# An expert stage with stacked high and low rows, two-pass gate/up products, and the rounded down weights made by GpSimd

## What was changed

Each expert's block has 64 token rows in place of 80. The transposed rows' high and rest parts stand side by side in one tile of 128 columns (`xs2`), so that one matmul gives rows 0 to 63 of PSUM from the high part and rows 64 to 127 from the rest; gate/up takes 16 matmuls, eight with `gu_hi` and eight with `gu_lo`. ScalarE copies the 128x512 product to SBUF (`gs`), and four float32 matmuls against `fold` (two identities of 64 stacked) add the two halves and transpose in one go, which replaces `turn_hidden`. Silu then works on the transposed hidden; VectorE multiplies twice (to float32 and to float32r) and subtracts for the rest. `dn_hi` has two buffers and is made by GpSimd (`down_top`), between the gather and the scatter; ScalarE no longer makes it. The halves in which `gu` is split go by the contraction index, not by gate and up.

An expert with more than 64 tokens gets further blocks. One such extra block always runs (65 steps in place of 64), its expert number read from a table that VectorE computes; up to 14 more run only if there are so many. The table takes some 35 small VectorE operations in the routing, and one more product; the slot table in device memory that was there for over 80 rows is gone. The embedding product `pp` is stored to device memory before the experts and read back behind them. Two quarters of `wpg` are split within the last expert step and two behind it, all by ScalarE and VectorE.

```diff
-CAP = 80
-NBLK = (S + CAP - 1) // CAP
-SLOTS = NBLK * CAP * NE
+CAP = 64
+EX = 1
+NX = 16
+NS = NE + EX
+BLOCKS = 960
...
-        dn_hi = at("dn_hi", 120, [P, 2, D], F32R)
+        dn_hi = [at(f"dn_hi{i}", (120, 88)[i], [P, 2, D], F32R) for i in range(2)]
         xg = [at(f"xg{i}", 104 + 4 * i, [P, D]) for i in range(2)]
...
-        xt_hi = [at(f"xt_hi{i}", xt_place[i], [P, ND, CAP], F32R) for i in range(2)]
-        xt_lo = [at(f"xt_lo{i}", xt_place[i] + XT_KB, [P, ND, CAP], F32R) for i in range(2)]
...
-        ht_hi = [at(f"ht_hi{i}", 112 + 2 * XT_KB + HT_KB * i, [P, 2, CAP], F32R) for i in range(2)]
-        ht_lo = [at(f"ht_lo{i}", 112 + 2 * XT_KB + HT_KB * (2 + i), [P, 2, CAP], F32R) for i in range(2)]
+        xs2 = [at(f"xs2_{i}", (112, CONST + 12)[i], [P, ND, 2 * CAP], F32R) for i in range(2)]
+        hs2 = [at(f"hs2_{i}", 116 + i, [P, 2, 2 * CAP], F32R) for i in range(2)]
+        gs = [at(f"gs{i}", (118, CONST + 4)[i], [P, 2 * FE]) for i in range(2)]
+        sg = [at(f"sg{i}", CONST + 10 + i, [P, 2, CAP]) for i in range(2)]
+        hf = [at(f"hf{i}", CONST + 10.5 + i, [P, 2, CAP]) for i in range(2)]
...
+            sp.wait_ge(extra_ok, 1)
+            extra_e = sp.value_load(eid_i[0:1, 0:1], min_val=0, max_val=NE - 1)
+            sp.wait_ge(gu_mm, NE - (NBUF - 1))
+            load_gate_up(extra_e, 0)
+            sp.wait_ge(y_mm, NE - (NBUF - 1))
+            load_down(extra_e, 0)
...
+            def down_top(e, u, i):
+                pool.wait_ge(dn_in[u], i * 16 + 32)
+                past(pool, y_mm, e - 1)
+                pool.sem_inc(dma_go, 1)
+                pool.tensor_copy(dn_hi[u % 2][:], dn[u][:]).then_inc(dn_top, 1)
...
             with pool.Fori(1, NE // NBUF) as i:
                 for u in range(NBUF):
                     gather(i * NBUF + u, u, i)
+                    down_top(i * NBUF + u - 2, (u + 2) % NBUF, i if u >= 2 else i - 1)
                     scatter((i - 1) * NBUF + u, u, i - 1)
...
+            def gate_up_top(u, b, kh):
+                c = slice(HK * kh, HK * (kh + 1))
+                act.activation(gu_hi[b][:, :, c].rearrange("p r k n -> p r (k n)"),
+                               gu[u][:, :, c].rearrange("p r k n -> p r (k n)"), ACT.Copy).then_inc(gu_top, 1)
...
-            def gate_up_top(e, u, i):
-                act.wait_ge(gu_in[u], i * 32 + 32)
-                past(act, gu_mm, e - 1)
-                for r in range(2):
-                    act.activation(gu_hi[u % 2][:, r], gu[u][:, r], ACT.Copy).then_inc(gu_top, 1)
-            def down_top(e, u, i):
-                act.wait_ge(dn_in[u], i * 16 + 32)
-                act.activation(dn_hi[:], dn[u][:], ACT.Copy).then_inc(dn_top, 1)
-            def rows_top(e, b, wait_gu=True):
+                pp_copy(g)
+            act.wait_ge(pp_sb, 2 * NT)
+            for t in range(NT):
+                act.dma_start(pp_dram[P * t:P * (t + 1), :], pp[:, t]).then_inc(pp_out, 16)
+            def rows_top(e, b):
                 act.wait_ge(xt_mm, e + 1)
-                if wait_gu:
-                    past(act, gu_mm, e - 1)
-                for half in range(2):
-                    ins = act.activation(xt_hi[b][:, 4 * half:4 * half + 4],
-                                         bank[half][:, 0:4 * CAP].rearrange("p (k c) -> p k c", k=4), ACT.Copy)
-                ins.then_inc(xt_top, 1)
-            def hidden_top(e, b, wait_y=True):
-                act.wait_ge(ht_mm, e + 1)
-                if wait_y:
-                    past(act, y_mm, e - 1)
-                act.activation(ht_hi[b][:], bank[4 + b][:, 0:2 * CAP].rearrange("p (j c) -> p j c", j=2), ACT.Copy)\
-                    .then_inc(ht_top, 1)
-            def silu_step(e, b, wait_mul=True):
+                act.activation(xs2[b][:, :, 0:CAP], bank[0][:].rearrange("p (k c) -> p k c", k=ND), ACT.Copy)\
+                    .then_inc(xt_top, 1)
+            def product_out(e, b):
                 act.wait_ge(gu_mm, e + 1)
-                if wait_mul:
-                    past(act, ht_mm, e - 1)
-                act.activation(hm[b][0:CAP], bank[2 + b][0:CAP, 0:FE], ACT.Silu).then_inc(silu, 1)
+                act.activation(gs[b][:], bank[1 + b][:], ACT.Copy).then_inc(gs_ok, 1)
+            def silu_step(e, b):
+                act.wait_ge(f_mm, e + 1)
+                act.activation(sg[b][:], bank[3 + b][:, 0:2 * CAP].rearrange("p (j c) -> p j c", j=2), ACT.Silu)\
+                    .then_inc(silu, 1)
...
+            def expert_step(i, u):
                 e = i * NBUF + u
-                (i1, u1), (i2, u2) = [(i, u - d) if u >= d else (i - 1, u - d + NBUF) for d in (1, 2)]
-                if not first:
-                    hidden_top(e - 1, u1 % 2)
-                if not first and not (isinstance(e, int) and e == 1):
-                    result_out(e - 2, u2 % 2, 16 * (i2 * 2 + u2 // 2))
-                if not first:
-                    down_top(e - 1, u1, i1)
+                n = e if isinstance(e, int) else None
+                iu, nu = (i, u + 1) if u + 1 < NBUF else (i + 1, 0)
+                i1, u1 = (i, u - 1) if u else (i - 1, NBUF - 1)
+                if n != 0 and n != NS - 1:
+                    act.wait_ge(gu_in[nu], iu * 32 + 32)
+                    for kh in range(2):
+                        gate_up_top(nu, nu % 2, kh)
+                if n == NS - 1:
+                    ple_top(0)
+                    ple_top(1)
+                product_out(e, u % 2)
+                if n != NS - 1:
+                    rows_top(e + 1, nu % 2)
+                if n != 0:
+                    result_out(e - 1, u1 % 2, 16 * (i1 * 2 + u1 // 2))
                 silu_step(e, u % 2)
...
+            def gate_up_rest(e, u, kh):
+                c = slice(HK * kh, HK * (kh + 1))
+                dve.wait_ge(gu_top, e * 2 + (kh + 1))
+                dve.tensor_tensor(*(m[:, :, c].rearrange("p r k n -> p r (k n)") for m in (gu_lo[u], gu[u])),
+                                  gu_hi[u % 2][:, :, c].rearrange("p r k n -> p r (k n)").bitcast(F32), ALU.subtract)\
                     .then_inc(gu_rest, 1)
             def down_rest(e, u):
                 dve.wait_ge(dn_top, e + 1)
-                dve.tensor_tensor(dn_lo[u][:], dn[u][:], dn_hi[:].bitcast(F32), ALU.subtract).then_inc(dn_rest, 1)
-            for r in range(2):
-                gate_up_rest(0, 0, r)
+                dve.tensor_tensor(dn_lo[u][:], dn[u][:], dn_hi[u % 2][:].bitcast(F32), ALU.subtract).then_inc(dn_rest, 1)
...
             def rows_rest(e, b):
                 dve.wait_ge(xt_top, e + 1)
-                for half in range(2):
-                    ins = dve.tensor_tensor(xt_lo[b][:, 4 * half:4 * half + 4],
-                                            bank[half][:, 0:4 * CAP].rearrange("p (k c) -> p k c", k=4),
-                                            xt_hi[b][:, 4 * half:4 * half + 4].bitcast(F32), ALU.subtract)
-                ins.then_inc(xt_rest, 1)
-            def hidden_rest(e, b):
-                dve.wait_ge(ht_top, e + 1)
-                dve.tensor_tensor(ht_lo[b][:], bank[4 + b][:, 0:2 * CAP].rearrange("p (j c) -> p j c", j=2),
-                                  ht_hi[b][:].bitcast(F32), ALU.subtract).then_inc(ht_rest, 1)
+                dve.tensor_tensor(xs2[b][:, :, CAP:2 * CAP], bank[0][:].rearrange("p (k c) -> p k c", k=ND),
+                                  xs2[b][:, :, 0:CAP].bitcast(F32), ALU.subtract).then_inc(xt_rest, 1)
             def gated(e, b):
                 dve.wait_ge(silu, e + 1)
-                dve.tensor_tensor(hm[b][0:CAP], hm[b][0:CAP], bank[2 + b][0:CAP, FE:2 * FE], ALU.mult)\
-                    .then_inc(h_mul, 1)
-            def expert_step(i, u, first=False, last=False):
+                up = bank[3 + b][:, 2 * CAP:4 * CAP].rearrange("p (j c) -> p j c", j=2)
+                dve.tensor_tensor(hf[b][:], up, sg[b][:], ALU.mult)
+                dve.tensor_tensor(hs2[b][:, :, 0:CAP], up, sg[b][:], ALU.mult).then_inc(h_mul, 1)
+                dve.wait_ge(h_mul, e + 1)
+                dve.tensor_tensor(hs2[b][:, :, CAP:2 * CAP], hf[b][:], hs2[b][:, :, 0:CAP].bitcast(F32), ALU.subtract)\
+                    .then_inc(hs_ok, 1)
+            def expert_step(i, u):
                 e = i * NBUF + u
-                if not first:
-                    hidden_rest(e - 1, (u + 1) % 2)
-                if not last:
-                    gate_up_rest(e + 1, (u + 1) % NBUF, 0)
-                if not first:
-                    down_rest(e - 1, (u - 1) % NBUF)
-                if not last:
-                    gate_up_rest(e + 1, (u + 1) % NBUF, 1)
-                gated(e, u % 2)
-                if not last:
-                    rows_rest(e + 1, (u + 1) % 2)
+                n = e if isinstance(e, int) else None
+                nu = (u + 1) % NBUF
+                if n != 0:
+                    gated(e - 1, (u + 1) % 2)
+                if n != NS - 1:
+                    for kh in range(2):
```

(163 more changed lines are left out.)

313 lines of the change are left out of this document (144 added, 169 removed).

## The computation

```python
def hierarchical_route(xf, ...):          # top-1 of 8 groups, then top-2 of the 8 experts of that group
    ...
    return expert_ids, weights            # two of 64 experts for each of 512 tokens

def moe_dispatch(xf, expert_ids, weights, w_gate, w_up, w_down):
    ...
    def expert_block(args):
        xb, e = args                      # rows of the tokens that chose expert e
        hdn = jax.nn.silu(xb @ w_gate[e]) * (xb @ w_up[e])     # [.., 1024] @ [1024, 256], twice
        return hdn @ w_down[e]                                 # [.., 256] @ [256, 1024]
    ...

h = h + moe_dispatch(m, ids, wts, w_e_gate[i], w_e_up[i], w_e_down[i]).reshape(B, S, D)
n3 = rmsnorm(h, g_ple[i])
h = h + jax.nn.sigmoid(n3 @ w_ple_gate[i]) * (p[i] @ w_ple_proj[i])
```

## Where the time went without the edit

| what | value |
|---|---|
| median of 3 executions | 1403.84 us |
| the profiled execution's span | 1401.8 us |
| PE, DVE, ACT, POOL busy, whole span | 1285.3, 837.8, 741.6, 384.0 us |
| expert stage, 700 to 1260 us (560 us): PE busy | 539.29 us, granted clock 1.00 |
| the same stretch: DVE, ACT, POOL busy | 458.56, 436.36, 300.61 us |
| the same stretch: DMA share, rate | 0.85, 331 GB/s |

### Its profile

One profiled execution on the slowest core, in us unless ns is written; L12 is line 12 of the kernel. 1 busy time (PEld: TensorE's weight loads), 2 busy tenths in 40 slices (PEclk: granted clock), 3 DMA queues, 4 the chain that ended last, 5 costly groups with the idle time before them and its releaser, 6 DMA issues.

```text
span 1401.8 us, 16228 instructions
## 1 busy us (share of the span) xinstructions
PE 1285.3 (92%) x5780; PEld 937.5 (67%) x5780; DVE 837.8 (60%) x931; ACT 741.6 (53%) x946; POOL 384.0 (27%) x314
## 2 busy tenths in 40 slices
PE   3998899999999999987899999999999999999377
PEld 2777456888888888864566666666666666666265
DVE  5553234123341534356678788888888887878573
ACT  4242146213232322232687777877787778777444
POOL 2011000000000401100355555555555555554200
PEclk9999699999999999998999999999999999999789
DMA  9000201222233143623588888888888888884511
GB/s 344 2 1 0 90 0 65 86 95 90 90 99 112 61 141 115 233 107 149 196 318 340 326 328 330 323 337 325 345 322 345 318 346 320 343 326 179 223 69 45
DMA packets 91528, 276.34 MB, mean 197 GB/s; under 512 B 19136, under 2 KB 52928, under 8 KB 66144
## 3 DMA queue, kind: packets, MB, share of 16 engines
q1 hardware_dynamic: 70528, 258.49, 48.5%
q0 software_dynamic: 12336, 8.57, 2.1%
q10 hardware_dynamic: 8624, 8.73, 1.8%
HBM read 283.98 MB, written 25.31 MB: 221 GB/s over the span
## 4 chain that ended last, share of the span: by engine, by line
PE 60%; ACT 15%; DVE 12%; issue 10%; ACTq 1%; DMA 1%; POOL 0%; DVEq 0%; POOLq 0%; SPq 0%
PE bank L1522 17%; PE bank L1524 16%; PE bank L1523 16%; ACT gu_hi L920 5%; ACT dn_hi L925 4%; DVE gu_lo L1321 4%; ACT ysb L955 2%; PE bank L1827 2%; PE bank L1628 2%; PE bank L1627 2%; DVE xt_lo L1405 2%; ACT xt_hi L933 1%; PE bank L1647 1%; DVE hm L1417 1%; PE bank L1739 1%
## 5 line engine op out<-in xcount | busy, mean ns | idle before, releaser
L1321 DVE TENSOR_TENSOR gu_lo<-gu,gu_hi 128x2048 fp32r<-128x2048 f32 x128 | 292.2, 2283 | 7.1 <-ACT gu_hi L902 6.2
L920 ACT ACTIVATE gu_hi<-gu 128x2048 fp32r<-128x2048 f32 x126 | 234.2, 1915 | 0.0
L1522 PE MATMUL bank<-gu_hi,xt_hi 128*80 128x512 f32 x512 | 204.7, 400 | 11.2 <-DVE xt_lo L1405 10.9
L1523 PE MATMUL bank<-gu_lo,xt_hi 128*80 128x512 f32 x512 | 201.5, 394 | 0.0
L1524 PE MATMUL bank<-gu_hi,xt_lo 128*80 128x512 f32 x512 | 201.0, 393 | 0.0
L1184 DVE TENSOR_TENSOR unit_lo<-unit_raw,unit_hi 128x2048 fp32r<-128x2048 f32 (+1 forms) x36 | 80.3, 2231 | 153.0 <-ACT unit_hi L794 153.0
L587 POOL DMA_INDIRECT y_rows<-ysb,idx_y x64 | 100.7, 1573 | 229.8 <-ACT ysb L955 229.8
L1326 DVE TENSOR_TENSOR dn_lo<-dn,dn_hi 128x2048 fp32r<-128x2048 f32 x64 | 146.7, 2293 | 19.5 <-ACT dn_hi L925 19.5
L574 POOL DMA_INDIRECT xg<-m_rows,idx_x x64 | 110.7, 1729 | 91.5 <-PE bank L1827 65.0
L794 ACT ACTIVATE unit_hi<-unit_raw 128x2048 fp32r<-128x2048 f32 (+1 forms) x36 | 65.5, 1820 | 127.8 <-PE bank L1524 118.0
L925 ACT ACTIVATE dn_hi<-dn 128x2048 fp32r<-128x2048 f32 x64 | 123.4, 1928 | 0.0
(11 more groups left out here) (311 smaller groups left out, 2354.7 us busy)
## 6 DMA issues: line engine op xcount, KB each, us to landing
gu<-in_w_e_gate_dram SPq DMA_DIRECT2D x64, 1024.0 KB, 7.4
gu<-in_w_e_up_dram SPq DMA_DIRECT2D x64, 1024.0 KB, 10.4
dn<-in_w_e_down_dram SPq DMA_DIRECT2D x64, 1024.0 KB, 5.6
unit_raw<-in_w_in_dram SPq DMA_DIRECT2D x20, 1024.0 KB, 5.0
unit_raw<-in_w_gproj_dram SPq DMA_DIRECT2D x8, 768.0 KB, 4.4
unit_raw<-in_w_mla_o_dram SPq DMA_DIRECT2D x4, 1024.0 KB, 4.7
unit_raw<-in_w_out_dram SPq DMA_DIRECT2D x4, 1024.0 KB, 4.9
wpg<-in_w_ple_gate_dram SPq DMA_DIRECT2D x4, 1024.0 KB, 9.3
```

The costliest lines, as they stand in the source:

```text
L920: act.activation(gu_hi[u % 2][:, r], gu[u][:, r], ACT.Copy).then_inc(gu_top, 1)
L1321: dve.tensor_tensor(gu_lo[u][:, r], gu[u][:, r], gu_hi[u % 2][:, r].bitcast(F32), ALU.subtract)\
L1522: pe.matmul(dst, a_top, b_top, start=(start and n == 0), stop=False)
L1523: pe.matmul(dst, a_top, b_rest, start=False, stop=False)
```

## A guess before measuring

VectorE was to become the bound at 8.2 + 1.4 + 0.4, about 10.0 to 10.1 us a step. The stage's 31 us more, about 4 for routing and about 5 back summed to 1434 us; forecast 1430, range 1368 to 1468.

## Measured

The kernel now needs 1.3% more time.

The kernel after takes 1424.3 us (median of 4 executions, 1423.03 to 1425.16), the kernel before 1405.7 us beside it; the ratio is 1.013, 95% interval 1.0109 to 1.0152: slower by 1.3%, clear of the noise. The profiled execution's span is 1423.4 us.

A forecast was written before the change was run, and what follows sets the result against it.

The forecast's parts named there:

- TensorE stops being the bound: Expert stage: TensorE, busy 539 of 560 us before, loses 8 of 36 wide matmuls, and VectorE becomes the bound.
- its own need: TensorE's time per expert after the change, by the wide matmuls' share: about 7.8 us, folding included.
- The copy and VectorE exclude each other: Expert stage: GpSimd's dn_hi copy does not run freely beside VectorE, adding 1.4 us to the period.
- the one that starts first holds the other back: Between GpSimd and VectorE operations on SBUF, the earlier starter delays the other; no size given.
- The copy's length, 1.9 us: GpSimd's 128x2048 copy of dn_hi, estimated at 1.9 us from a 128x512 copy of 608 ns.
- some 0.5 us of it hides beside VectorE's PSUM reads: Of the 1.9 us GpSimd copy, perhaps 0.5 us run behind VectorE's reads of PSUM.
- the 8.2 us put in: VectorE's work per expert: 4.6 us gu_lo, 2.3 us dn_lo and small pieces, about 8.2 us.
- The period before: Expert stage of the kernel before: 9.76 us an expert, from 82 of the eight-per-expert matmuls in 100 us.
- The stage's forecast of 31 us more: Expert stage: 65 x 10.1 = 656 us against 64 x 9.76 = 625, 31 us more.
- Start and end: Longer routing adds about 4 us; splitting wpg earlier and without GpSimd's 5.6 us gives back about 5.
- The way to the other side: Copy falls into gaps or beside PSUM reads; VectorE's period about 8.8 us, time about 1351 us.
- The worse case: GpSimd's row of indirect DMAs, index copies and long copy, waiting for subtractions: some 10.7 us, 1470 us.

## Afterwards

### Why the prediction was right, and where its terms were off

The forecast was 1430 us (1368 to 1468), slower; 1424.3 us was measured. The main cause of the slowdown is the one that it named: GpSimd's copy of the down weights shuts VectorE out. With that copy alone put back on ScalarE the kernel took 1321.5 us, 102.8 us less than after and 6% less than before. With a fill of nearly the same length in its place, which reads nothing and leaves VectorE alone, it took 1368.8 us in one execution: 55.5 us less than after, and already below the kernel before. The rest of the change (stacked rows, two passes, 64 rows, the 65th block, not taken apart further) thus gains some 85 us against the kernel before, and the copy's place gives back more. That the forecast came within 6 us is in part luck: several of its terms were off and cancelled.

- **TensorE stops being the bound: right; its own need was put too low.** It was busy 539 of 560 us before and 488 after, while VectorE went from 459 to 558. The forecast gave TensorE 7.8 us an expert after the change, the share of the wide matmuls that stay. With the copy on ScalarE TensorE is the bound again, without a gap (500.00 of 500 us), and its row is 8.52 us: transposes 1.0, down products 2.8, folding 0.9, gate/up 3.8. Before it was 9.5 us (539.29 us in 56.6 periods), so the change takes 1.0 us off it, not 2. This term didn't enter the forecast's sum, as VectorE's row was longer.
- **The copy and VectorE exclude each other: right.** The forecast took this from an index copy of 0.24 us that took 1.72 us beside long subtractions, and from a VectorE operation of 4.53 us that ended with a GpSimd one. After, a 128x128 subtraction takes 2.47 us where it takes 0.29 us without the copy. A fill of 1.83 us, which reads nothing, ran beside long subtractions in 37 of 65 steps and made none longer (4.49 us a pair). The forecast added that the one that starts first holds the other back; in the kernel after the records don't bear this out, as the small subtraction starts 0.41 us ahead of the copy and waits for it. The Trainium skill, page "SBUF — State Buffer", section "Who interferes with whom", says that a VectorE instruction with two SBUF inputs contends with a GpSimd instruction that reads SBUF, not with one that only writes it; the runs with the copy and with the fill agree with that rule.
- **The copy's length, 1.9 us, worked out from a 128x512 copy of 0.61 us: right,** 1.90 us. That some 0.5 us of it hides beside VectorE's PSUM reads was wrong: the loop holds all of it (with the copy halved to 1.05 us the period fell by 0.85 us), and VectorE's PSUM reads run earlier, beside the gather's issue, which ends 0.83 us behind the subtraction before it. The hold costs VectorE 2.47 - 0.29 = 2.18 us, not 1.4. VectorE's own work was less than the 8.2 us put in, 10.10 - 2.18 = 7.9 us, and the 0.4 us for index copies and gaps isn't there: VectorE was busy 558.10 of 560 us. That the three misses cancel is luck: 10.0 to 10.1 us was forecast, 10.10 us measured.
- **The period before was mis-sized.** Counting 82 matmuls in 100 us gave 9.76 us; the window cut steps in two, and the steps alternate between 9.3 and 10.5 us. Over 49 whole steps it is 9.90 us. The stage's forecast of 31 us more was therefore 64 x 0.14 = 9 us too high. Its two ends gave a further 8 us: by the periods alone (65 x 10.10 - 64 x 9.90 = 22.9 us) it should be 22.9 us longer, and it is 15.0. In the last two steps after, the small subtraction takes 0.29 us again and the periods are 9.03 and 8.43 us.
- **Start and end were off by 2 and 5 us, the other way.** The stage's first product comes 6.35 us later (4 forecast). With the copy on ScalarE it came at 675.1 us in place of 677.75, and the first gather 2.65 us earlier, ahead of all that the two kernels do differently, so part of that differs between executions. The 5 us from splitting the last weights earlier did not arrive: the first transposes of the last part start 19.3 us after the last result is copied out, in place of 20.7, and at the end 0.3 us are lost. What took the 1.7 us in between wasn't tried. All terms together gave 1434 us, of which the forecast made 1430.
- **The way to the other side** was a period of 8.8 us, set by VectorE, and 1351 us if the copy cost nothing. Without it on GpSimd the period is 8.52 us, set by TensorE, and the time 1321.5 us, so that way was there, by about 30 us larger than put. The worse case, 10.7 us set by GpSimd's own row, was given as 1470 us; its terms add up to 1474.

Not foreseen as a cost of its own: GpSimd's queue. With the fill, which doesn't hold VectorE, the kernel took 1368.8 us and not 1321.5, half of its steps at 10.1 us, paced by GpSimd's row of index copies, indirect transfers and fill, its index copies waiting for VectorE's long subtractions. In the kernel before, the same copy on GpSimd took 1433.7 us against 1406.2, and there the trace points to the queue: VectorE was busy only 403 of 500 us, and TensorE waited for gathered rows. How the 103 us divide between the hold and the queue in the kernel after can't be read off, since one loop runs through both; the fill bounds it only roughly, at 55.5 us without the hold and 47.3 us left with the queue.

### What to carry to other kernels

Before work moves to a lightly busy GpSimd, look whether it reads SBUF and whether VectorE's operations have two SBUF operands; where VectorE's row is nearly full, add the length of the moved work to it, not to GpSimd's alone. Then add up GpSimd's own row too, with its index copies and transfers as long as they are beside VectorE's work. An operation whose duration doesn't fit its size, such as 2.47 us for 128x128, can hold a wait within the instruction, which the idle column doesn't show. Take a period from first and last start over many whole steps, not from a count in a short window.

### What the runs showed of the hardware

- GpSimd converts 128x2048 float32 to float32r in 1.90 us, as fast as ScalarE (1.90 us), and 128x1024 in 1.05 us; its fill of 128x2048 takes 1.83 us.
- The indirect gather's issue takes 0.96 to 0.97 us where it starts with no long VectorE subtraction under way, and 2.78 us where it starts 0.33 us into one of 128x2048 with two SBUF operands (`dn_lo`), ending 0.83 us behind it. That issue doesn't hold VectorE: a 128x128 subtraction with two SBUF operands took 0.29 us beside it.
- GpSimd's fill and VectorE's subtractions of 128x2048 with two SBUF operands run side by side at full length, 1.83 us and 4.49 us for two.
- With the copy on ScalarE the core's DMA engines moved 384 GB/s over 500 us at a share of 0.99. The Trainium skill, page "HBM Reference", section "Specifications (TRN2)", says that a core streaming alone measures well above its share of about 358 GB/s; the 384 GB/s agree.
